# Output weights and first MLP weights requested in pieces between the attention's heads, in place of two bursts

## The edit

w_out is requested as eight pieces of 128 rows, one every third head from head 10 (heads 10 to 31). The 19 requests of the first MLP group are the same ones as before, but each has its own place, one at every fifth head from head 35 to head 125, in the order of `wparts` (which was already used for the later groups), and each keeps the waits that the burst had. Sizes of the first MLP group's pieces, buffers, and the work of the other engines do not change.

```diff
--- before.py
+++ after.py
@@ -152,6 +152,7 @@
     out += [("qprep", 0), ("qprep", 1), ("qk", 0), ("qk", 1)] + [x for x in conv if x]
     out += [("modload", 0), ("modload", 1)]
     mods = [("mod", k) for k in range(len(MODS))] + [("modB",)]
+    outs, first = [("oload", kc) for kc in range(8)], wparts(0)
     for n in range(NQ * 8):
         qt, h = n // 8, n % 8
         if n + 2 < NQ * 8:
@@ -166,14 +167,14 @@
             out += [m] + ([("modload", m[1] + 2)] if m[0] == "mod" and m[1] + 2 < len(MODS) else [])
         if n == 3:
             out += [("convy", NCB - 1, c) for c in range(4)]
-        if n == 10:
-            out += [("oload",)]
+        if n >= 10 and (n - 10) % 3 == 0 and outs:
+            out += [outs.pop(0)]
         if 48 <= n < 80:
             out += [("wscale", n - 48)]
-        if n == 84:
-            out += [("load", 0)]
+        if n >= 35 and n % 5 == 0 and first:
+            out += [first.pop(0)]
     out += pv_steps(NQ * 8 - 1) + [("yfin", NQ - 1)]
-    assert not mods
+    assert not mods and not outs and not first
     out += [("oh",), ("n2a", 0)]
     for t in range(NOWN):
         out += [("op", t)]
@@ -995,7 +996,7 @@
                                   PS[6].bitcast(BF16)[:, 0:512].rearrange("p (c t) -> p c t", t=128)).then_inc(v_yT, 1)
                 elif kind == "wscale":
                     kc, o = step[1] // 4, (step[1] % 4) * 256
-                    q.wait_ge(d_wout, 32)
+                    q.wait_ge(d_wout, 128)
                     q.wait_ge(v_gt, 4)
                     V.tensor_tensor(wout[:, kc, o:o + 256], wout[:, kc, o:o + 256], gt1b[:, o:o + 256], ALU.mult).then_inc(v_ws, 1)
                 elif kind == "oh":
@@ -1095,28 +1096,20 @@
                         q.wait_ge(p_mod, k - 1 - NGATE)
                     G.dma_start(out=wm[k % 2][:], in_=wmod_v[:, :, b * 256:(b + 1) * 256]).then_inc(d_wm[k % 2], 16)
                 elif kind == "oload":
+                    kc = step[1]
                     q.wait_ge(a_etab, 8)
-                    for i in range(2):
-                        G.dma_start(out=wout[:, i * 4:(i + 1) * 4, :], in_=wout_v[:, i * 4:(i + 1) * 4, :]).then_inc(d_wout, 16)
+                    G.dma_start(out=wout[:, kc, :], in_=wout_v[:, kc, :]).then_inc(d_wout, 16)
                 elif kind == "qprep":
                     qt = step[1]
                     q.wait_ge(p_vc, 2)
                     G.memset(qB[0:64, :, qt * 128:(qt + 1) * 128], 0.0).then_inc(g_qb, 1)
-                elif kind == "load":
-                    gi = step[1]
-                    j0, n, s = GSTART[gi], FF_GROUPS[gi], gi % 2
-                    q.wait_ge(v_ln, LN * NCB)
-                    q.wait_ge(a_yc, 4 * NCB)
-                    for kc in range(8):
-                        G.dma_start(out=wupg[s][:, kc, 0:n * 128], in_=wup_v[:, kc, j0 * 128:(j0 + n) * 128]).then_inc(d_upg[s], 16)
-                    for kc in range(8):
-                        G.dma_start(out=wupv[s][:, kc, 0:n * 128], in_=wup_v[:, kc, DFF + j0 * 128:DFF + (j0 + n) * 128]).then_inc(d_upv[s], 16)
-                    for i in range(n):
-                        G.dma_start(out=wdn[s][:, i, :], in_=wdn_d[(j0 + i) * 128:(j0 + i + 1) * 128, :]).then_inc(d_dn[s], 16)
                 elif kind == "wload":
                     gi, what, x = step[1:]
                     j0, n, s = GSTART[gi], FF_GROUPS[gi], gi % 2
-                    if gi == 1:
+                    if gi == 0:
+                        q.wait_ge(v_ln, LN * NCB)
+                        q.wait_ge(a_yc, 4 * NCB)
+                    elif gi == 1:
                         q.wait_ge(p_n2, 17)
                         q.wait_ge(p_op, NOWN)
                     else:
```

## The program it belongs to

```python
def reference(x, c, ctx, c_ctx, w_mod, b_mod, g_norm1, w_in, rpb, conv_w, conv_b, ln_g, ln_b,
              w_out, g_norm2, w_up, ffn_conv_w, ffn_conv_b, w_down, g_final):
...
        mod = (c_act @ w_mod[l] + b_mod[l])[:, None, :]                 # (B, 1, 6D)
        sh1, sc1, gt1, sh2, sc2, gt2 = jnp.split(mod, 6, axis=-1)
...
        h = modulate(rms_norm(x, g_norm1[l]), sh1, sc1)
        hc = modulate(rms_norm(ctx, g_norm1[l]), csh1, csc1)
        q, k, v, a, g = jnp.split(h @ w_in[l], SPLITS, axis=-1)
...
        y_na = neighbourhood_attention(heads(q), heads(k), heads(v), k_c, v_c, key_tok, bias)
        y_cv = conformer_conv(a, g, conv_w[l], conv_b[l], ln_g[l], ln_b[l])
        x = x + gt1 * (jnp.concatenate([y_na, y_cv], axis=-1) @ w_out[l])
...
        h2 = modulate(rms_norm(x, g_norm2[l]), sh2, sc2)
        x = x + gt2 * conv_ffn(h2, w_up[l], ffn_conv_w[l], ffn_conv_b[l], w_down[l])
    return rms_norm(x, g_final)
```

## Baseline

| | before |
|---|---|
| time, median of 3 runs | 1017.7 us (1015.56 to 1018.98) |
| profiled execution, its own time | 1021.69 us |
| its span on the slowest core (core 5) | 1020.6 us |
| spans of the eight cores | 1010.8, 1014.8, 1013.3, 1015.2, 1014.3, 1020.6, 1017.0, 1011.6 us |
| TensorE busy | 883.1 us (87%) |
| ScalarE / VectorE / GpSimd busy | 540.5 / 706.9 / 407.8 us |

### Profiler output for the unedited kernel

The page is one execution under the profiler, slowest core; times in us unless marked ns, Lnnn a source line. Parts: engine busy times, 40 slices in busy tenths (PEclk is TensorE's granted clock), DMA queues, the critical chain, the costliest instruction groups (busy, mean ns, idle before and its releaser), DMA issues.

```text
span 1020.6 us, 20352 instructions; the slowest of 8 cores (1010.8 to 1020.6 us)
## 1 busy us (share of the span) xinstructions
PE 883.1 (87%) x6884; PEld 501.6 (49%) x6884; DVE 706.9 (69%) x1104; ACT 540.5 (53%) x877; POOL 407.8 (40%) x507
## 2 busy tenths in 40 slices
PE   0289999899748877689997999999999999999984
PEld 0234444345327766664554545555555555555542
DVE  4345476666577788463998777976866866876787
ACT  1022333424458868575666455555555555555664
POOL 3012023022021115100007767666757756764774
PEclk9999999999889989798999999999999999999997
DMA  8996143242378646904412414224214212400223
GB/s 166 171 200 163 63 112 84 71 111 52 77 137 120 70 58 81 139 4 143 125 63 48 64 18 75 37 35 59 32 22 63 37 22 38 62 11 1 83 104 145
DMA packets 58630, 80.78 MB, mean 79 GB/s; under 512 B 6049, under 2 KB 43169, under 8 KB 58530
## 3 DMA queue, kind: packets, MB, share of 16 engines
q0 software_dynamic: 42112, 41.76, 29.2%
q1 hardware_dynamic: 16418, 37.73, 12.3%
HBM read 99.38 MB, written 8.39 MB: 106 GB/s over the span
## 4 chain that ended last, share of the span: by engine, by line
PE 64%; DVE 13%; issue 7%; ACT 7%; DMA 5%; POOL 2%; DVEq 0%; ACTq 0%; another core or an unknown queue 0%; POOLq 0%
PE psbig L698 13%; PE psbig L705 13%; PE psbig L719 13%; PE psbig L509 12%; ACT sb_pT L781 4%; DMA sb_wmS<-w_mod 4%; PE psbig L666 3%; PE psbig L592 3%; PE psbig L624 2%; DMA sb_wm<-w_mod 2%; DVE sb_xm L1052 2%; PE psbig L637 1%; DVE sb_gl L1040 1%; ACT sb_gl L816 1%; PE psbig L548 1%
## 5 line engine op out<-in xcount | busy, mean ns | idle before, releaser
L1139 POOL TENSOR_TENSOR sb_vl<-sb_vl,sb_v 128x410 f32<-128x410 f32 (+3 forms) x114 | 128.5, 1127 | 232.2 <-DVE sb_vl L1046 231.8
L698 PE MATMUL psbig<-sb_h2T,sb_wupg 128*128 128x412 bf16 (+3 forms) x912 | 173.7, 334 | 10.5 <-DVE sb_gl L1043 10.5
L705 PE MATMUL psbig<-sb_h2T,sb_wupv 128*128 128x412 bf16 (+3 forms) x912 | 173.7, 334 | 0.0
L719 PE MATMUL psbig<-sb_wdn,sb_hid 128*128 128x512 bf16 x704 | 166.6, 381 | 4.9 <-POOL sb_hid L1146 3.8
L509 PE MATMUL psbig<-sb_hT,sb_win 128*128 128x512 bf16 (+3 forms) x672 | 136.0, 357 | 11.0 <-DVE sb_hT L895 3.6
L781 ACT ACTIVATE sb_pT<-psbig 128x896 bf16<-128x896 f32 (+1 forms) x136 | 118.1, 904 | 38.9 <-PE psbig L624 32.2
L1146 POOL TENSOR_TENSOR sb_hid<-sb_sl,sb_vl 128x410 bf16<-128x410 f32 (+3 forms) x114 | 127.4, 1118 | 24.8 <-POOL sb_vl L1139 24.3
L698 PEld LDWEIGHTS psbig<-sb_h2T,sb_wupg 128*128 128x128 bf16 x912 | 88.5, 99 | 84.1 <-issue 12.5
L816 ACT ACTIVATE sb_gl<-psbig,sb_fcb,sb_fcw 128x410 f32<-128x410 f32 (+3 forms) x114 | 77.1, 676 | 97.9 <-PE psbig L698 97.8
L705 PEld LDWEIGHTS psbig<-sb_h2T,sb_wupv 128*128 128x128 bf16 x912 | 89.0, 99 | 66.1
L1052 DVE TENSOR_TENSOR sb_xm<-psbig,sb_xm 128x1024 f32<-128x1024 f32 x96 | 115.9, 1216 | 2.2 <-PE psbig L719 2.1
(11 more groups left out here) (136 smaller groups left out, 1212.0 us busy)
## 6 DMA issues: line engine op xcount, KB each, us to landing
sb_xt<-x SPq DMA_DIRECT2D x19, 512.0 KB, 5.8
sb_wm<-w_mod POOLq DMA_DIRECT2D x16, 512.0 KB, 8.0
sb_xr<-x SPq DMA_DIRECT2D x16, 512.0 KB, 3.7
out<-sb_xm SPq DMA_DIRECT2D x16, 512.0 KB, 2.6
sb_wdn<-w_down POOLq DMA_DIRECT2D x22, 256.0 KB, 4.2
sb_wupg<-w_up POOLq DMA_DIRECT2D x32, 128.0 KB, 3.1
sb_wupv<-w_up POOLq DMA_DIRECT2D x32, 128.0 KB, 3.0
sb_bst<-btab SPq DMA_DIRECT2D x8, 448.0 KB, 5.0
```

The costliest lines, as they stand in the source:

```text
L698: mm = T.matmul(PS[bg][:, 0:no + 2], wupg[s][:, kc, i * 128:(i + 1) * 128], h2T[:, kc, o0:o0 + no + 2], start=(kc == 0), stop=(kc == 7))
L705: mm = T.matmul(PS[bg + 1][:, 0:no + 2], wupv[s][:, kc, i * 128:(i + 1) * 128], h2T[:, kc, o0:o0 + no + 2], start=(kc == 0), stop=(kc == 7))
L719: mm = T.matmul(PS[b0 + half][:, :], hid[:, i, t * 128:(t + 1) * 128], wdn[s][:, i, half * 512:(half + 1) * 512], start=(i == 0), stop=(i ...
L1139: G.tensor_tensor(vl[k][:, 0:no], vl[k][:, 0:no], v2[k][:, 0:no], ALU.add).then_inc(g_va, 1)
```

## A guess before measuring

Around the change the attention's 136 heads bound the kernel, with TensorE full from there to the end. 1017.7 - 8.4 (two TensorE stops) = 1009.3, plus 1 us for new small waits: 1010.3 us, range 1004.5 to 1016.5.

## On the chip

New time over old: 0.9967, so close to no change.

| | before | after |
|---|---|---|
| time, median | 1017.67 us (21 runs) | 1014.67 us (21 runs) |
| ratio to before, 95% interval | | 0.9967 (0.9957 to 0.9978) |
| span of the slowest core in the profile | 1020.6 us (core 5) | 1015.7 us (core 6) |
| mean of the eight cores' spans | 1014.7 us | 1010.4 us |

The account below looks back on a forecast made before the run.

Parts of the forecast that it names:

- the gain: Attention stretch behind the MLP burst: slowest core gains 8.4 to 11 us, both TensorE stops shrinking to almost nothing.
- the price of the output pieces: Heads 10 to 31, shared with modulation loads: no separate sum, only 1 us added for new small waits.
- two stops of TensorE (4.4 and 3.9 us): Behind the MLP burst: 4.44 us without releaser, 3.94 us for queued modulation weights; together 8.4 us, to almost vanish.
- 12 missing ScalarE passes: Core 5, 24 us before 432 us: 14 passes instead of 26, about 11 us, 8.4 us of it the two stops.
- the gain reaches the end: Behind the attention: TensorE is full to the end, so what attention gives back shifts the end.
- 1 us for new small waits: Added to 1009.3 us for small waits newly caused by the change, giving 1010.3 us.
- the competition of the two kinds of loads: Heads 10 to 31: output pieces delay modulation loads; TensorE waits at three or four heads, 2 to 3 us each.
- the likely cause of the 4.4 us in the old burst: TensorE's 4.44 us stop without releaser behind the MLP burst: most likely instruction words fetched behind the burst.
- its worst case: Waits for modulation weights on every core, instruction fetches hit as well: 12 us lost for 8.4 won, 1021 us.

## Review

### Why the prediction was wrong: the gain was right, the price of the output pieces was not

The main cause of the outcome is that the change is two changes of opposite sign. Spreading the 19 loads of the first MLP weights gains 6.8 us: with the output weights requested in one go again, the kernel ran in 1010.5 us against 1017.3 (ratio 0.9936, interval 0.9921 to 0.9950). Spreading the output weights' loads over heads 10 to 31 loses 2.6 us alone (1019.9 us against 1017.3, ratio 1.0026, interval 1.0012 to 1.0040) and about 3.5 us on top of the other half, which leaves the 3.3 us measured. The two prices of the output pieces do not differ beyond their intervals. Both parts work on one thing: TensorE stops for its own instructions, which are fetched by DMA, when the DMA engines are full of data.

**Right: the gain.** The forecast took 8.4 to 11 us for the stretch behind the MLP burst, from two stops of TensorE (4.4 and 3.9 us) and 12 missing ScalarE passes on the slowest core. On that core, heads 91 to 111 went from 31.4 to 21.0 us, and ScalarE made 25 passes in its stretch instead of 14. In the mean of the cores these heads went from 29.8 to 21.2 us, 8.6 us. Before, TensorE stood still there for 6.0 us with no wait named in the profile and for 2.0 us waiting for modulation weights; after, for neither.

**Right: the gain reaches the end.** Behind the attention TensorE is full. The mean time from the last exponential to the end of the span was 564.7 us before and 563.5 us after, so nothing that the attention gave back was lost there.

**The step that failed: 1 us for new small waits.** The forecast put 1 us on whatever the spread pieces would cost. It was 5.7 us in the attention: 2.4 in heads 13 to 33, 1.9 in heads 34 to 47, 1.4 in heads 80 to 90 and 112 to 135. Most of the first two came from the output pieces; with the output weights in one go again those two stretches took 22.0 and 14.4 us instead of 23.9 and 16.0. The last part is not theirs: heads 80 to 90 and 112 to 135 took 33.5 us in that run too, against 32.0 before. The forecast of 1010.3 us is close to the 1010.5 us of the kernel that spreads the MLP weights alone, that is, to the change without the part that was underpriced.

**Why that step failed.** The output pieces were expected to cost almost nothing, but their old burst had cost nothing either: heads 0 to 12, which it ran beside, took 16.8 us with it and 16.9 us without. It lay from 300 to 320 us, and for some 5 us of that time TensorE waits for ScalarE's table loads in any case (core 1, 300 to 310 us: 4.41 busy us, at a DMA share of 1.15, before; 4.52 at 0.01, after). As pieces the weights fell on heads 13 to 33, right behind three modulation loads, because GpSimd issues in order and waits at each of these: DMA share 0.97 and 0.93 from 320 to 340 us instead of 0.72 and 0.42 on core 1, and TensorE 6.78 and 7.69 busy us of 10 instead of 9.18 and 9.27. The forecast named the competition of the two kinds of loads, but looked for it in the wrong place: TensorE was to wait for modulation weights, 2 to 3 us at three or four heads. Such waits vanished from the profile (the longest one was 0.2 us). What waited was the fetch of TensorE's own instructions, which the forecast had named as the likely cause of the 4.4 us in the old burst and then priced only in its worst case. Stops without a named wait grew from 0.9 to 4.9 us in heads 13 to 47, 4.0 of the 4.3 us that these heads lost.

**That the stops are instruction fetches is shown by their places and by the packets.** Counted in exponentials begun (one per head), the stops above 1 us lie at 24, 31, 39, 46 and at 90, 97, 104 and 118, 7 to 8 heads apart or a multiple of it and at the same instruction on all cores, however the loads were scheduled; the loads set only which of these places stop TensorE, and for how long. With 128 wait instructions more at the start of TensorE's stream they moved by half that distance, to exponentials 28, 35, 93, 107 and 114 among others; a cause in the work of the heads would have left them where they were. The trace shows the fetches too: 16 KB packets on a DMA queue of the kind "instruction", and all 103 such stops of the six kernels traced ended 0.7 to 1.8 us after one of them. The packet itself is not slower behind a burst (0.96 us in the median over the attention, 0.93 us behind the MLP burst of the kernel before); it begins late. In the 17 stops longer than 3.5 us it began only 1.4 to 4.4 us after TensorE had stopped.

The lengths of the stops go with the bytes on the DMA engines: up to 6.9 us behind the MLP burst (in the kernel before up to 6.6 us, at a DMA share of 1.17 to 1.23), up to 5.5 us among the output pieces, at most 2.5 us with only the MLP weights spread. They do not go with the number of requests: eight extra requests of 8 KB at the same heads left heads 13 to 33 at 21.5 us.

The Trainium skill, "Runtime: NRT & Kernel Launch", section "Instruction fetch mechanics", says that an engine fetches its instructions in blocks of 256 (16 KiB) over a DMA queue of its own. By that page, 128 instructions are half a block, and the trace agrees: they moved the stops by half their distance, and the packets have 16 KB. The page also calls this fetch hidden behind the issue of instructions; here the measurement differs, with 5.7 to 9.7 us of stops per core where loads pile up and 2.2 us where they do not. The Trainium skill, "DMA: Bandwidth & Descriptors", section "Queues, rings and completion order", says under "Arbitration" that a DMA engine takes turns between queues one packet at a time. No run here shows the turns themselves.

**Left open.** Why the fetch begins late behind data is not shown; that its turn comes late in the DMA engines is an argument. The lower clock that follows a stop has a price of its own, which was not separated: the granted clock fell from 1.00 to 0.83 in the 10 us in which a stop of 3.80 us ended, and to 0.57 in the 8 us around a stop of 6.62 us. And with the instruction stream shifted by 128 instructions the same schedule took 1018.4 us in a single run instead of 1014.4, so some 4 us can hang on which heads the blocks of instructions happen to end in. The comparisons above are free of this, as the other schedules leave TensorE's instructions and the places of the stops unchanged.

### What to carry to other kernels

Before a burst of loads is spread, ask what the compute engines do while it runs: the burst behind which TensorE stopped was worth 6.8 us to spread, and the one that ran in part while TensorE was idle for another reason cost nothing where it was. Look in the trace when the pieces are really issued, as a place in the list is not a time. Where TensorE stops with no releaser, at even distances in the instruction stream, look at the instruction queues in the DMA view: here every such stop above 1 us ended just behind a packet of 16 KB there, and a schedule that moves bytes must leave room for these fetches. Change one burst at a time, since the sum of two changes hides one that loses.

### What was not expected of the hardware

- A stop for instructions reached 6.91 us behind a burst (core 6, with the MLP weights in one go and the output weights spread), and such stops added up to 15.8 us on that core within the attention.
- 128 wait instructions at the start of the kernel (the attention began no later with them, at 295.2 us in the mean against 296.1) changed the stops in the attention from 5.7 to 9.1 us per core (one run).
- The fetched packet lay close before its use: in all 103 stops above 1 us TensorE went on 0.7 to 1.8 us after a 16 KB instruction packet had ended, and the packet took 0.93 us in the median where the DMA share was above 1 (behind the MLP burst of the kernel before), 0.96 us over the whole attention.
- Around the 6.62 us stop of core 6 before the change the granted clock of TensorE averaged 0.57, so most of those 8 us were at the 1.2 GHz level, where 1.00 is 2.4 GHz; it was at 0.90 in the next 8 us:

```profile
400.00:408.00 8.00, 5.59 (x118) 5.12 (x118) 5.92 (x16) 6.19 (x8) 8.00 (x17) 1.00 1.17 136
408.00:416.00 8.00, 3.12 (x45) 3.15 (x46) 0.89 (x3) 1.83 (x2) 1.42 (x3) 0.57 1.18 156
416.00:424.00 8.00, 5.94 (x114) 5.41 (x111) 5.36 (x14) 5.99 (x7) 1.43 (x2) 0.90 1.23 175
```
